# Ends of the mix stage and the routing of a three-block model rearranged: products with v before the turns, the four choices of a token pair at a time

## The diff under test

In the mix stage TensorE forms the products of the attention weights with v before it turns the convolution half, and each token tile waits for its own copy only. ScalarE copies the last projected columns ahead of the square of the convolution. VectorE starts the convolution's first multiply ahead of piece 12, multiplies with the gain before the norm's root is there, and splits piece 13 after the convolution half's low parts. In the routing only the first normed tile is made ahead of the choice, and the second behind it. The logits are compared without the factor of the norm, which ScalarE puts into the exponentials; experts of other groups get a large negative addend, so that the best two are found among all 32; the one-hot tables of all four choices are made in one operation each; ranks lie in a PSUM bank of their own and are read there; picks and shares have semaphores of their own, and the shares are turned after the first gate and up. The gathered rows are copied in two halves.

```diff
@@ -1518,29 +1518,28 @@
                     ins = pe.transpose(dst[:, i * P:(i + 1) * P], h[:, tt, (4 * j + i) * P:(4 * j + i + 1) * P], ident[:, :])
                 ins.then_inc(turned, 1)
 
-            def outs():
-                for c in in_copied:
-                    pe.wait_ge(c, done + IN_CHUNKS)
+            def outs(tt):
+                pe.wait_ge(in_copied[tt], done + IN_CHUNKS)
                 pe.wait_ge(m["aT_sb"], DA_HEADS)
-                for tt in range(TT):
-                    dst = banks(ATTN_BANK[tt])
-                    for hd in range(DA_HEADS):
-                        a, col = maT[hd], slice(hd * DA_V, (hd + 1) * DA_V)
-                        v0, v1 = (proj[:, i, VV + hd * DA_V:VV + (hd + 1) * DA_V] for i in range(TT))
-                        if tt == 0:
-                            ins = pe.matmul(dst[:, col], a[:, 0:P], v0, start=hd == 0, stop=True, skip_group_check=True)
-                        else:
-                            pe.matmul(dst[:, col], a[:, P:2 * P], v0, start=hd == 0, stop=False, skip_group_check=True)
-                            ins = pe.matmul(dst[:, col], a[:, 2 * P:], v1, start=False, stop=True, skip_group_check=True)
-                    ins.then_inc(m["out"], 1)
+                dst = banks(ATTN_BANK[tt])
+                for hd in range(DA_HEADS):
+                    a, col = maT[hd], slice(hd * DA_V, (hd + 1) * DA_V)
+                    v0, v1 = (proj[:, i, VV + hd * DA_V:VV + (hd + 1) * DA_V] for i in range(TT))
+                    if tt == 0:
+                        ins = pe.matmul(dst[:, col], a[:, 0:P], v0, start=hd == 0, stop=True, skip_group_check=True)
+                    else:
+                        pe.matmul(dst[:, col], a[:, P:2 * P], v0, start=hd == 0, stop=False, skip_group_check=True)
+                        ins = pe.matmul(dst[:, col], a[:, 2 * P:], v1, start=False, stop=True, skip_group_check=True)
+                ins.then_inc(m["out"], 1)
 
             in_quarters(pe, "mix_in", 7, after)
 
             def front(products):
+                outs(0)
+                outs(1)
                 pe.wait_ge(h_ready, H_AT["mix"] + 1)
                 for tt in range(TT):
                     turn_half(tt, 0)
-                outs()
                 pe.wait_ge(turn_low, 4 * MIX_TURN + 1)
                 products(0, 0)
                 pe.wait_ge(turn_low, 4 * MIX_TURN + 2)
@@ -1642,8 +1641,8 @@
             turned_a(2)
             turned_a(3)
             piece(13)
+            copies(5)
             conv_root_act()
-            copies(5)
             act.wait_ge(used, b + IN_PIECES)
             for tt in range(TT):
                 high_half(tt, 0, tt + 1)
@@ -1718,9 +1717,13 @@
             def weight(i):
                 return conv_w[:, i * D_CONV:(i + 1) * D_CONV].rearrange("p (o n) -> p o n", o=1).to_broadcast([P, TT, D_CONV])
 
+            acc = both(CG, D_CONV)
+
+            def conv_unshifted():
+                dve.wait_ge(m["u"], 1)
+                dve.tensor_tensor(acc, both(XC, D_CONV), weight(2), ALU.mult)
+
             def conv():
-                acc = both(CG, D_CONV)
-                dve.tensor_tensor(acc, both(XC, D_CONV), weight(2), ALU.mult)
                 dve.wait_ge(m["shifted"], 7 * 16)
                 dve.wait_ge(m["cleared"], 1)
                 dve.tensor_tensor(by_tile(shifted[0]), by_tile(shifted[0]), weight(1), ALU.mult)
@@ -1732,16 +1735,18 @@
                 dve.tensor_tensor(acc, acc, both(BG, D_CONV), ALU.mult).then_inc(m["conv"], 1)
 
             def conv_norm():
+                hc = h[:, :, 0:D_CONV]
+                dve.wait_ge(m["conv"], 1)
+                g_row = conv_gain.rearrange("p (o n) -> p o n", o=1).to_broadcast([P, TT, D_CONV])
+                dve.tensor_tensor(hc, acc, g_row, ALU.mult)
                 dve.wait_ge(m["sq"], 3)
                 dve.tensor_reduce(conv_sum, both(XC, D_CONV).rearrange("p a (b n) -> p a b n", n=D_CONV // 8), AX,
                                   ALU.add).then_inc(m["sum"], 1)
                 dve.wait_ge(m["root"], 3)
                 step(dve.reciprocal(conv_sum, conv_root))
-                v = both(CG, D_CONV).rearrange("p a (b n) -> p a b n", n=D_CONV // 8)
+                v = hc.rearrange("p a (b n) -> p a b n", n=D_CONV // 8)
                 r = conv_sum.rearrange("p (a b o) -> p a b o", a=TT, o=1).to_broadcast([P, TT, 8, D_CONV // 8])
-                step(dve.tensor_tensor(v, v, r, ALU.mult))
-                g_row = conv_gain.rearrange("p (o n) -> p o n", o=1).to_broadcast([P, TT, D_CONV])
-                dve.tensor_tensor(h[:, :, 0:D_CONV], both(CG, D_CONV), g_row, ALU.mult).then_inc(h_ready, 1)
+                dve.tensor_tensor(v, v, r, ALU.mult).then_inc(h_ready, 1)
 
             def low_half(tt, j, number):
                 dve.wait_ge(turn_high, 4 * MIX_TURN + number)
@@ -1774,14 +1779,14 @@
             weights(2)
             weights(3)
             piece(11)
+            conv_unshifted()
             piece(12)
-            dve.wait_ge(m["u"], 1)
             conv()
-            piece(13)
             conv_norm()
             dve.wait_ge(used, b + IN_PIECES)
             for tt in range(TT):
                 low_half(tt, 0, tt + 1)
+            piece(13)
             for tt in range(TT):
                 dve.wait_ge(m["sq"], tt + 4)
                 dve.tensor_reduce(out_stat(tt, "sum"),
...
@@ -1869,7 +1874,7 @@
         batch_y = area.take(D)
         spread = area.take(TOKENS)
         item_gate, item_act, item_aT = area.take(P), area.take(P), area.take(P)
-        ROUTE = banks(0)
+        ROUTE, RANKS = banks(0), banks(2)[:, 0:3 * EXPERTS]
         CNT = 2 * TT * (GROUPS + EXPERTS)
         experts = [t[f"w_exp_{n}_2"].rearrange("o g e k n -> (o g e) k n") for n in ("gate", "up", "down")]
 
@@ -1887,67 +1892,54 @@
         def route_dve(dve, step):
             dve.wait_ge(e["tables"], 1)
             dve.memset(group_pad, -3e38)
-            for tt in range(TT):
-                normed_x(dve, 8, tt)
+            normed_x(dve, 8, 0)
             dve.wait_ge(e["logits"], 1)
             dve.memset(plan_f, 0.0)
             n = GROUPS + EXPERTS
             parts = ROUTE[:, 0:CNT].rearrange("p (a i n) -> p a i n", a=TT, i=2)
-            step(dve.tensor_copy(by_tile(logits_low), parts[:, :, 1, :]))
-            have_rstd(dve, 8)
-            for tt in range(TT):
-                c = slice(tt * n, (tt + 1) * n)
-                ins = dve.tensor_tensor(logits[:, c], parts[:, tt, 0, :], logits_low[:, c], ALU.add)
-            step(ins)
-            for tt in range(TT):
-                c = slice(tt * n, (tt + 1) * n)
-                ins = dve.tensor_scalar(logits[:, c], logits[:, c], rstd[:, tt:tt + 1], None, ALU.mult)
-            step(ins)
             lg = by_tile(logits)
-
-            step(dve.tensor_copy(by_tile(group_pad)[:, :, 0:GROUPS], lg[:, :, 0:GROUPS]))
+            step(dve.tensor_copy(lg, parts[:, :, 1, :]))
+            step(dve.tensor_tensor(by_tile(group_pad)[:, :, 0:GROUPS], parts[:, :, 0, 0:GROUPS], lg[:, :, 0:GROUPS], ALU.add))
             for tt in range(TT):
                 c = slice(8 * tt, 8 * tt + 8)
                 step(dve.max(group_top[:, c], group_pad[:, c]))
                 ins = dve.max_index(group_at[:, c], group_top[:, c], group_pad[:, c])
             step(ins)
             highest = by_tile(group_top)[:, :, 0:1]
-            dve.tensor_tensor(by_tile(group_exp), lg[:, :, 0:GROUPS], highest.to_broadcast([P, TT, GROUPS]),
-                              ALU.subtract).then_inc(e["gexp_in"], 1)
             step(dve.tensor_copy(group, by_tile(group_at)[:, :, 0]))
-            dve.tensor_scalar(group_off, group, float(PER_GROUP), None, ALU.mult)
+            dve.tensor_tensor(lg[:, :, GROUPS:], parts[:, :, 0, GROUPS:], lg[:, :, GROUPS:], ALU.add)
             for tt in range(TT):
-                ins = dve.tensor_scalar(group_hot[:, GROUPS * tt:GROUPS * (tt + 1)], iota[:, 0:GROUPS], group[:, tt:tt + 1],
-                                        None, ALU.is_equal)
+                ins = dve.tensor_scalar(group_other[:, GROUPS * tt:GROUPS * (tt + 1)], iota[:, 0:GROUPS], group[:, tt:tt + 1],
+                                        NEG, ALU.not_equal, ALU.mult)
             step(ins)
-
             for tt in range(TT):
-                hot = group_hot[:, GROUPS * tt:GROUPS * (tt + 1)].rearrange("p (g o) -> p g o", o=1)
-                ins = dve.tensor_tensor(group_pick[:, EXPERTS * tt:EXPERTS * (tt + 1)].rearrange("p (g e) -> p g e", g=GROUPS),
+                other = group_other[:, GROUPS * tt:GROUPS * (tt + 1)].rearrange("p (g o) -> p g o", o=1)
+                ins = dve.tensor_tensor(mine[:, EXPERTS * tt:EXPERTS * (tt + 1)].rearrange("p (g e) -> p g e", g=GROUPS),
                                         lg[:, tt, GROUPS:].rearrange("p (g e) -> p g e", g=GROUPS),
-                                        hot.to_broadcast([P, GROUPS, PER_GROUP]), ALU.mult)
```

(112 more changed lines are left out.)

## The program it belongs to

```python
# mix stage: short convolution beside differential attention
proj = rms_norm(h, attn_norm_g) @ w_in
xc, b_gate, c_gate, q, k, v = split(proj)              # 512 columns each
y = b_gate * causal_depthwise_conv(c_gate * xc, conv_w)          # width 3
y_conv = group_rms_norm(y, 8 groups) * conv_out_g
a = softmax(q1 k1) - lam * softmax(q2 k2)                        # causal, 4 heads
y_attn = rms_norm(a @ v, subln_g) * (1 - lam_init)
h = h + concat([y_conv, y_attn]) @ w_out
# routing and experts: 4 groups of 8 experts, the two best of the best group
hn = rms_norm(h, ffn_norm_g)
g_idx, g_gate = argmax, max of softmax(hn @ w_router_group)
top_vals, top_idx = top_k((hn @ w_router_expert)[group g_idx], 2)
weight = softmax(top_vals) * g_gate
out = h + sum over the two: weight * (silu(hn @ w_gate[e]) * (hn @ w_up[e])) @ w_down[e]
```

## Baseline

| | before |
|---|---|
| time, median of 3 runs | 1643.48 us |
| the profiled execution | 1646.32 us |
| its span | 1644.6 us |
| PE busy | 1454.7 us (88%) |
| DVE busy | 897.7 us (55%) |
| ACT busy | 623.3 us (38%) |
| DMA queue q1, share of 16 engines | 64.9%, 392.20 MB |
| in 40 slices of 41.1 us: GB/s of the last 12 | 307 408 418 417 417 418 418 417 417 418 418 272 |

### Profiler output for the unedited kernel

How to read it: one execution, slowest core, us unless ns; L and a number is a source line. 1 busy time by engine, 2 the same in 40 slices (tenths; PEclk the granted TensorE clock), 3 DMA queues, 4 the chain that set the end, 5 groups by cost and what they waited for, 6 DMA issues and landing times.

```text
span 1644.6 us, 23709 instructions
## 1 busy us (share of the span) xinstructions
PE 1454.7 (88%) x9164; PEld 1133.4 (69%) x9164; DVE 897.7 (55%) x1248; ACT 623.3 (38%) x819; POOL 30.8 (2%) x69
## 2 busy tenths in 40 slices
PE   7999999699999999999999999898677667767666
PEld 5888887588888888877788888777544434434433
DVE  4877647847776777765557776686621121111111
ACT  5434446344434634466554444664211011011010
POOL 4000000000000000000010000000000000000000
PEclk9999999899999999999999999999798988879887
DMA  7665644036565465645446565455799999999996
GB/s 215 204 204 179 205 160 166 33 103 204 179 204 179 156 223 171 209 137 168 138 145 218 179 201 182 154 180 207 307 408 418 417 417 418 418 417 417 418 418 272
DMA packets 170769, 396.63 MB, mean 241 GB/s; under 512 B 9507, under 2 KB 107891, under 8 KB 154336
## 3 DMA queue, kind: packets, MB, share of 16 engines
q1 hardware_dynamic: 169152, 392.20, 64.9%
q0 software_dynamic: 1440, 3.72, 0.9%
q10 hardware_dynamic: 128, 0.03, 0.0%
HBM read 393.83 MB, written 1.05 MB: 240 GB/s over the span
## 4 chain that ended last, share of the span: by engine, by line
PE 71%; DMA 11%; SPq 8%; DVE 6%; ACT 2%; issue 2%; DVEq 0%; ACTq 0%
PE psum L545 16%; PE psum L256 12%; PE psum L257 11%; PE psum L258 11%; DMA pair_ring<-in_w_exp_up 9%; PE psum L551 8%; SPq L2104 8%; PE psum L2156 4%; PE psum L2177 2%; PE psum L2196 1%; DMA pair_ring<-in_w_exp_down 1%; DVE low L251 1%; DVE hT L421 1%; ACT hT L411 1%; PE psum L1280 1%
## 5 line engine op out<-in xcount | busy, mean ns | idle before, releaser
L251 DVE TENSOR_TENSOR low<-raw,high 128x2048 fp32r<-128x2048 f32 x179 | 409.3, 2291 | 211.9 <-ACT high L247 211.4
L247 ACT ACTIVATE high<-raw 128x2048 fp32r<-128x2048 f32 x179 | 341.3, 1910 | 149.7 <-PE psum L551 89.8
L545 PE MATMUL psum<-hT,high 128*128 128x512 f32 x1152 | 288.0, 392 | 1.9 <-DVE low L251 1.9
L545 PEld LDWEIGHTS psum<-hT,high 128*128 128x128 f32 x1152 | 209.3, 189 | 41.1 <-DVE low L251 2.2
L256 PE MATMUL psum<-high,hT 128*128 128x512 f32 x512 | 208.2, 407 | 12.1 <-DVE low L2428 5.0
L258 PE MATMUL psum<-high,hT 128*128 128x512 f32 x512 | 203.1, 397 | 0.0
L257 PE MATMUL psum<-low,hT 128*128 128x512 f32 x512 | 202.8, 396 | 0.0
L2177 PE MATMUL psum<-pair_ring,scratch 128*32 128x256 f32 x1984 | 141.0, 437 | 56.2 <-DMA pair_ring<-in_w_exp_up 55.1
L551 PEld LDWEIGHTS psum<-hT,low 128*128 128x128 f32 x1152 | 157.2, 190 | 11.2
L551 PE MATMUL psum<-hT,low 128*128 128x256 f32 x1152 | 160.6, 282 | 0.0
L2177 PEld LDWEIGHTS psum<-pair_ring,scratch 128*32 128x32 f32 x1984 | 66.8, 122 | 126.2 <-DMA pair_ring<-in_w_exp_up 73.0
(11 more groups left out here) (336 smaller groups left out, 1479.6 us busy)
## 6 DMA issues: line engine op xcount, KB each, us to landing
pair_ring<-in_w_exp_down SPq DMA_DIRECT2D x64, 1024.0 KB, 22.3
pair_ring<-in_w_exp_gate SPq DMA_DIRECT2D x62, 1024.0 KB, 22.1
pair_ring<-in_w_exp_up SPq DMA_DIRECT2D x62, 1024.0 KB, 22.8
raw<-in_ffn_w_gate SPq DMA_DIRECT2D x88, 512.0 KB, 4.1
raw<-in_ffn_w_up SPq DMA_DIRECT2D x88, 512.0 KB, 5.0
raw<-in_ffn_w_down SPq DMA_DIRECT2D x88, 512.0 KB, 4.5
raw<-in_gla_w_in SPq DMA_DIRECT2D x24, 512.0 KB, 4.6
raw<-in_sb_w_in SPq DMA_DIRECT2D x24, 512.0 KB, 4.6
```

The costliest lines, as they stand in the source:

```text
L247: act.activation(high[:, p % RING, :], raw_of(p), ACT.Copy).then_inc(rounded, 1)
L251: dve.tensor_tensor(low[:, p % RING, :], raw_of(p), high[:, p % RING, :].bitcast(F32), ALU.subtract).then_inc(split, 1)
L545: pe.matmul(to.rearrange("p (o n) -> p o n", o=2), w_high, both_parts, start=kk == 0, stop=False, skip_group_check=True)
```

## On the chip

Change in run time: -0.38%.

The changed kernel took 1637.33 us (median of 15 runs, 1635.56 to 1641.38) against 1644.27 us for the kernel before beside it (15 runs). The ratio is 0.9962 with a 95% interval of 0.9952 to 0.9972: 6.3 us less, between 4.6 and 7.9. The two profiled spans differ by 9.1 us (1644.6 to 1635.5), of which 2.2 us is one stretch at the very end: the last eight products took 5.91 us in the profile before and 3.69 us in this one and in all six experiments.

A forecast was written before the change was run, and what follows sets the result against it. The prediction took expert weight loads (some 420 GB/s) to bound the kernel from about 1184 us. Mix stage 5.1 us plus routing 4.6 us made 9.7 us, just inside the 10.5 us gap: 1634.0 us, between 1631.0 and 1638.0.

The forecast's parts named there:

- The kernel waits for expert loads, and earlier use of the ring closes a hole in them: Expert weight loads: they bind from about 1184 us; the near-empty gap before, about 10.5 us, is the most to gain.
- What counts is the first pair's use: Expert ring: the gain is how much earlier TensorE uses the first weight pair, up to about 10.5 us.
- The mix stage ends 5.1 us earlier: Mix stage: about 3.3 us from products with v leaving the path and 1.8 us from a shorter conv chain.
- the convolution's chain: Mix stage: first multiply put ahead of its wait and piece 13's split moved behind shorten it by 1.8 us.
- The routing gives 4.6 us: Routing: normed tile and small steps 1.8, ranks' copy 0.3, picks 1.1, turned rows' copy 0.9; sum given as 4.6 us.
- The loss that was allowed for ScalarE: Routing: ScalarE's exponentials come later and may give back 0.8 us.
- The gather, the rank products and the first gate and up might run at the low clock: TensorE after routing: doubling these adds some 12 us, giving 1646; strongest way to the other side; slower had chance 0.02.

The follow-up runs named there:

- the routing part alone: The kernel before with only the change's routing edits and the old mix stage; 1639.15 us, ratio 0.9979 to the kernel before.
- the mix part alone: The kernel before with only the change's edits in the three mix functions and the old routing; 1640.66 us, ratio 0.9985 to the kernel before.

## Afterwards

### Why the change made the kernel 6.3 us faster, and not 9.7

The main cause: the end follows the start of the third expert item, and the change brought that forward by 6.9 us. From there to the landing of the last expert pair the load queue is busy at 417 to 418 GB/s, and in seven traces out of eight, with and without the change, it took 427.4 to 427.9 us. What ties the loads to that item is a wait in the code: the load of the thirteenth pair, the first of the second batch, waits for seven uses of pairs, and the seventh is the first half of the third item's gate and up. So it is not true of every pair that its load waits for the pair whose place it takes: the place of the thirteenth was last held by the fifth, and that of the fourteenth, which waits for eight uses, by the sixth. The 6.9 us (counted from a step ahead of the change) are 3.5 us from the mix stage and 4.4 us from the routing, less 1.1 us that the first two items lost. The last pair landed 7.3 us earlier, and the time fell by 6.3 us (4.6 to 7.9).

The sum forecast was 9.7 us. Of it 1.6 us was lost in the mix stage, where TensorE's clock fell, 0.2 us in the routing and 1.1 us in the first two items, which leaves 6.8. That the time of 1637.33 us still fell inside the forecast range (1631.0 to 1638.0 us) was luck in part: the first and the third of these losses were not among the forecast's terms.

- *The kernel waits for expert loads, and earlier use of the ring closes a hole in them.* Right. The hole in the load queue ahead of 1184 us, as loading missed against 418 GB/s, went from 10.9 to 4.3 us. With the routing part alone, whose loads started only 0.3 us earlier, the last pair still landed 4.0 us earlier.
- *What counts is the first pair's use.* This step failed. Counted from a step ahead of the change, the first pair was used 7.9 us earlier, and 9.6 us earlier when spare products kept TensorE's clock up, near the forecast of 9.7. But four pairs, 20 us of loading, later the thirteenth pair's load waits for the seventh use of a pair, the third item's first half, and there the queue went empty a second time (1.6 us of loading missed, 1.0 before). With the second gather moved behind the third item's gate and up that hole vanished, and the time from the first item's start to the last landing fell from 449.3 to 447.4 us (the end did not come earlier, as in that run the first item began 2.2 us later). With the exponential's table loaded early beside the spare products, the first item came 0.84 us earlier than with the spare products alone and the third 0.85 us later, and the last pair landed 0.75 us later.
- *A term was missing: the first two items.* The turn of the shares moved from ahead of the first gate and up to behind it, where VectorE copies them ahead of the first item's multiply. The first two items took 21.83 instead of 20.75 us; with the turn put back they took 20.84 us, and the last pair landed 0.5 us earlier.
- *The mix stage ends 5.1 us earlier.* The step failed in size: 3.5 us in the changed kernel, 2.3 us with the mix part alone. The work did leave the path: the out projection began 5.4 us earlier, 1.9 us of it from the convolution's chain (1.8 forecast, with VectorE waiting 1.31 us for ScalarE's square, which comes behind the copy of the last projected columns). But its first products then lost 1.9 us, which leaves the 3.5. The products with v had also been what TensorE did while its clock was low after an idle wait of 6.8 us; with them ahead of that wait, the engine was idle for 2.06 us, made eight turns in 1.1 us, was idle for another 1.11 us, and the clock fell to 1.2 GHz for the first products of the out projection: 9 of them ran at about 0.43 us in the changed kernel, 14 with the mix part alone, instead of 0.23 us. With spare products in the two gaps the granted clock stayed at 1.00, and the mix stage ended 5.1 us earlier than before the change. In its section "What's actually happening" the Trainium skill's page "TensorE: Matmul & The Clock Gate" says that the number of slow matmuls at a kernel's start differs from run to run of one and the same kernel. Here, in the middle of a kernel, this trace agrees in kind: 9 were slow in the changed kernel, and 14 in the one that differs from it only in the place of the second gather, which comes later. The section "Wait — 56ns, not 53.3ns?" of that page of the Trainium skill has 426.7 ns for 512 columns at the low clock and 215.7 ns at the high one; the rows agree on the first and show 0.23 us for the second.
- *The routing gives 4.6 us.* Nearly right: 4.4 us to the first gate and up, of which 3.3 lie ahead of the gather and 1.1 in the copy that now overlaps it. The loss that was allowed for ScalarE (0.8 us) was its table load of 1.28 us, which had been under the norm and now came after the choice; loaded early, it gave 0.88 us back. The Trainium skill's page "ScalarE: Activation LUTs", section "What ACT_TABLE_LOAD costs", has the same 1283 ns for the load and 1380 ns of drain beside it; the load agrees, and on the idle engine here the exponential starts 0.01 us after the load, without such a drain.
- *The gather, the rank products and the first gate and up might run at the low clock, which would double them and eat the gain.* No such loss came. The gather ran at the low clock in both kernels, with a granted clock of 0.50 for most of it, and took 7.89 us in both; so the price of a doubling was misread from the kernel before, whose gather was already at that clock (0.50 from 1172 to 1178 us). The row of the changed kernel (stretch, us, busy us of PE, PEld, DVE, ACT, POOL, granted clock, DMA share, GB/s):

```profile
1165.00:1170.00 5.00, 4.28 (x18) 4.31 (x19) 4.48 (x19) 0.06 (x1) 0.00 (x0) 0.50 1.00 407
```

### What to carry to other kernels

In a ring, look at which use of a buffer each later load waits for: after the first stall is closed, the next slow stretch of the consumer a few places later may set the loads. Work moved off TensorE's path may have been what it did while its clock was low; when it goes, the next products can pay for that, so compare the time of one product before and after. A small step moved "off the path" must be checked against the in-order engine that meets it again, as with the shares' copy on VectorE.

### What the runs showed of the hardware

TensorE was idle for 2.06 us, made eight turns in 1.1 us and was idle for 1.11 us before its clock fell; with spare products in these gaps it did not fall. How long it stayed low differed between kernels with the same order of work there (9, 9, 14 and 14 slow products in the four traces with this mix stage and no spare products). The gather, 32 products of 128x128 with a strided operand, took 7.89 us where the granted clock was 0.50 for most of it, and 7.85 us in the first batch, where it was 1.00.
